# GLA and NSA token mixing on one core: four query tiles are projected last, the compressed keys and values are made there, and the output projection's weights go on in the projections' ring

## The chip, the cores and the metric

The kernel runs on one core of a Trainium2 chip. The metric is the device time of one launch in microseconds. Before the change three runs took 2660.86, 2664.34 and 2664.78 us, with a median of 2664.34.

## The reference

One decoder layer for a prompt of 256 tokens and 8 sequences of 8 new tokens, together T = 320 columns. Everything is float32 in and out. The part that the change touches is the token mixing between two feed-forward blocks:

```python
(gq, gk, gv, ga, gr, nq, kc, vc, ks, vs, kw, vw, ng) = jnp.split(h @ w_in, SPLIT_POINTS, axis=-1)
...
o_g, gla_s = gla_chunked(heads(gq, GLA_HEADS), heads(gk, GLA_HEADS), heads(gv, GLA_HEADS),
                         heads(log_a, GLA_HEADS), gla_s0)
o_g = head_rms_norm(o_g, gla_norm_g) * jax.nn.silu(heads(gr, GLA_HEADS).astype(f32))
q = rope(heads(nq, NSA_HEADS), qpos).reshape(B, T, NSA_KV, NSA_GROUP, NSA_HD)
...
k_cmp = compress(cmp_all[:, :, 0], cmp_pos[0], cmp_w1[0], cmp_w2[0])
v_cmp = compress(cmp_all[:, :, 1], cmp_pos[1], cmp_w1[1], cmp_w2[1])
o_c, p_c = cmp_attention(q, k_cmp, v_cmp, qpos)
o_s = sel_attention(q, qpos, idx, ok, slc_all[:, :, 0], slc_all[:, :, 1], n_sel)
o_w = window_attention(q, qpos, win_all[:, :, 0], win_all[:, :, 1], win_pos)
o_n = g[..., 0:1] * o_c + g[..., 1:2] * o_s + g[..., 2:3] * o_w
mix = jnp.concatenate([o_g.reshape(B, T, GLA_WIDTH), o_n.reshape(B, T, NSA_WIDTH)], axis=-1).astype(h.dtype)
return mix @ w_out, cmp_rows, slc_rows, win_all[:, -w_buf:], gla_s
```

GLA is a linear attention with 4 heads of 128 by 256 and a recurrent state per sequence. NSA has 16 query heads on 4 key/value heads and three branches, of which the compressed one attends to 15 compressed keys.

## The kernel before

The kernel is one instruction stream per engine, written by hand, in a row of blocks. A block ends at a barrier: no engine starts the next block before all have ended this one. The block of `front` (L851) projects the input, runs GLA and makes the compressed hidden layer; the block of `attention` (L1529) runs the three NSA branches and the output projection. Every large product is made from three float32r products: high times high, high times low, low times high. VectorE makes the high part of a weight (a cast) and the low part (a subtraction); the pair is called a split.

**Units, halves and the ring.** The input projection has 44 column tiles of 128, in the order of `UNITS` (L796): GLA keys and queries, 12 key/value tiles (`T_KV`), 8 query tiles (`T_NQ`), 8 GLA value tiles (`T_GV`), 8 gate tiles (`T_GR`). The step for one tile is unit u. Its weights come in two halves of 8 row blocks, numbered j = 2u and 2u + 1, through a ring: 4 raw buffers, 4 low buffers, 3 high buffers. Half j is loaded when half j - 4 has been used (`load_half`, L942), and split when half j - 3 has been used (`split`, L1037); TensorE then does 24 matmuls on it (`products`, L1352). In VectorE's row, the pass for u splits half 2u + 3, does the small work due at u, and splits half 2u + 4. A query tile's half is loaded by two transfers of 256 KB, another's by one of 512 KB.

**Work beside the units.** After the matmuls of unit u, TensorE does the spare jobs due at u (`spare_jobs`, L822; `make_spare`, L1384), which alternate between banks 6 and 7. A job waits until its bank has been freed by the one who reads it: ScalarE, or VectorE for `rope` (the sine part of a rotation, `by_sine`, L1083) and `ms` (the variance of a GLA head, L1102). GpSimd multiplies by the cosine and adds (L1282, L1289). The GLA tables at L811 say at which unit TensorE makes a head's outputs (`OUT_AT`), joins the states of the 8 sequences (`JOIN_AT`, 1 MB of state per head through two buffers), makes the outer products (`OUTER_AT`), at which VectorE updates the state (`STATE_AT`), and at which ScalarE takes the root of all variances (`AT_ROOT`, 44, behind the last unit). GpSimd multiplies a head's output by its norm and gate when the gate tile's unit is done (L1341).

**The seam.** `attention` begins with a prelude. VectorE finishes the inverse root of the variances (L661 to L667), TensorE makes the compressed keys (L1861) and the prompt's own compressed values (L1867), spreads the inverse roots (L1875), and scores the compressed keys (L1884). VectorE scales GLA's output with the spread roots (L2050), ScalarE makes its high part (L2188) and VectorE its low part (`g_lo`, L2068).

**The loop of steps.** There are 20 items (12 pieces of the prompt, 8 sequences) and 22 steps with a lag of 2. In step i TensorE scores item i (L1744 or L1754), transposes the probabilities of item i - 2 (L1793), does one unit of the output projection if the table `UNIT_AT` (L1600) has one, transposes a sequence's past keys if `KEYS_AT` has one, and makes the outputs of item i - 2 (L1817, L1825). ScalarE copies the transposed probabilities out of the banks in between (L2154). Step 1 also waits for the softmax of the compressed scores (`cmp_weights`, L2005) and transposes it (L1772); steps 0 and 1 also make the compressed values of the samples (`values`, L1888, L1999). VectorE's row in step i is: look at item i, weigh item i - 1, split, values, add a finished unit into x (L1996). The 16 GLA units of the output projection stand in the steps 2 to 21 except 8, 12, 16 and 18; 16 NSA units follow the loop. Their weights have a ring of their own, of the same depths, filled from the start of the block. SyncE issues all loads of the block in the order of a sorted table (L1701).

## Time and profile before

| | us |
|---|---|
| median of 3 runs (2660.86 to 2664.78) | 2664.34 |
| the profiled execution | 2661.39 |
| its span, from the first to the last instruction | 2659.2 |
| the front's last stage, 1382 to 1422: span, TensorE busy | 40.0, 38.7 |
| the seam, 1422 to 1462: span, TensorE busy | 40.0, 24.3 |
| the start of the loop with units, 1462 to 1500: span, TensorE busy | 38.0, 38.0 |

A profile is of one execution. Busy time of TensorE counts matmuls, which are pipelined, so that a busy stretch is not a stretch at full speed; the granted clock beside it tells the speed, as a share of 2.4 GHz. A row of the table of stages has the window, its length, the busy time and count of TensorE's matmuls and weight loads, VectorE, ScalarE and GpSimd, then the clock, the DMA share and GB/s. A row of a timeline has the start, the duration, the engine, the source line, the operation with its tiles (out<-in) and the count, and in brackets the idle time ahead of it and what ended that. A matmul in plain float32 is two records, so that 32 matmuls of the code are x64.

### The profile page before, as it was taken

How to read it: one execution, taken by the hardware profiler on the slowest of the kernel's cores; microseconds unless marked ns; L12 is line 12 of the kernel's file. 1: busy time of each engine (PE TensorE's matmuls, PEld its weight loads, DVE VectorE, ACT ScalarE, POOL GpSimd, SP SyncE). 2: the span in 40 equal slices, each digit the busy share in tenths (PEclk: the TensorE clock that was granted, in tenths of full speed). 3: DMA queues.
4: the chain of work that ended last, by engine and by line, in shares of the span. 5: the costliest groups of instructions: out<-in, count | busy, mean ns of one | idle time of the engine just before them, and what ended most of it. 6: DMA issues, size and time to landing. Idle time of an engine off the chain costs nothing. (4 is left out here: it accounts for less than half of the span.)

```text
span 2659.2 us, 43808 instructions
## 1 busy us (share of the span) xinstructions
PE 2589.4 (97%) x17593; PEld 2515.0 (95%) x17593; DVE 1552.9 (58%) x1525; ACT 368.5 (14%) x841; POOL 615.7 (23%) x473
## 2 busy tenths in 40 slices
PE   8999999999999999999997999899999999999997
PEld 7999999899999988999996889799999999999996
DVE  4556555455555576776446666755655555565566
ACT  2000000111000013222113550311000000000002
POOL 1320231023023320563123002332023113202331
PEclk9999999999999999999997999899999999999998
DMA  7557555454665553566554423454555465455542
GB/s 211 144 152 177 148 152 147 123 157 134 173 167 142 142 128 105 141 152 160 158 155 140 119 70 111 127 142 136 163 153 147 132 169 142 135 164 152 148 130 83
DMA packets 736193, 381.03 MB, mean 143 GB/s; under 512 B 66338, under 2 KB 730786, under 8 KB 735858
## 3 DMA queue, kind: packets, MB, share of 16 engines
q1 hardware_dynamic: 717328, 372.29, 51.5%
q10 hardware_dynamic: 18786, 7.67, 1.4%
q8 instruction: 51, 0.84, 0.1%
q14 instruction: 28, 0.23, 0.0%
HBM read 370.60 MB, written 13.38 MB: 144 GB/s over the span
## 5 line engine op out<-in xcount | busy, mean ns | idle before, releaser
L340 PE MATMUL banks<-xh_before,wh_before 128*128 128x320 f32 x1408 | 436.5, 310 | 2.1 <-ACT proj L599 2.1
L341 PE MATMUL banks<-xl_before,wh_before 128*128 128x320 f32 x1408 | 435.7, 309 | 0.0
L342 PE MATMUL banks<-xh_before,wl_before 128*128 128x320 f32 x1408 | 435.7, 309 | 0.0
L340 PE MATMUL banks<-xh_after,wh_after 128*128 128x320 f32 x1376 | 426.0, 310 | 3.3 <-DVE wl_after L377 3.3
L342 PE MATMUL banks<-xh_after,wl_after 128*128 128x320 f32 x1376 | 425.9, 310 | 0.0
L341 PE MATMUL banks<-xl_after,wh_after 128*128 128x320 f32 x1376 | 425.8, 309 | 0.0
L631 POOL TENSOR_TENSOR proj<-proj 128x320 f32<-128x320 f32 x88 | 126.3, 1435 | 1293.3 <-ACT proj L601 1293.3
L375 DVE CAST wh_before<-raw 128x2048 fp32r<-128x2048 f32 (+1 forms) x152 | 164.6, 1083 | 311.5 <-PE banks L342 308.6
L377 DVE TENSOR_TENSOR wl_after<-raw,wh_after 128x2048 fp32r<-128x2048 f32 (+1 forms) x152 | 337.8, 2222 | 5.2
L377 DVE TENSOR_TENSOR wl_before<-raw,wh_before 128x2048 fp32r<-128x2048 f32 (+1 forms) x152 | 337.7, 2222 | 5.2
L375 DVE CAST wh_after<-raw 128x2048 fp32r<-128x2048 f32 (+1 forms) x151 | 163.9, 1086 | 283.7 <-PE banks L342 282.3
L340 PEld LDWEIGHTS banks<-xh_before,wh_before 128*128 128x128 f32 x1408 | 264.9, 188 | 2.7 <-ACT proj L599 2.3
L341 PEld LDWEIGHTS banks<-xl_before,wh_before 128*128 128x128 f32 x1408 | 264.9, 188 | 0.2 <-issue 0.2
L342 PEld LDWEIGHTS banks<-xh_before,wl_before 128*128 128x128 f32 x1408 | 264.8, 188 | 0.0
L340 PEld LDWEIGHTS banks<-xh_after,wh_after 128*128 128x128 f32 x1376 | 258.9, 188 | 3.5 <-issue 3.5
L341 PEld LDWEIGHTS banks<-xl_after,wh_after 128*128 128x128 f32 x1376 | 258.9, 188 | 0.0
L342 PEld LDWEIGHTS banks<-xh_after,wl_after 128*128 128x128 f32 x1376 | 258.9, 188 | 0.0
L1355 PE MATMUL banks<-xh_before,half_hi 128*128 128x320 f32 x696 | 220.9, 317 | 0.0
L1357 PE MATMUL banks<-xh_before,half_lo 128*128 128x320 f32 x704 | 218.9, 311 | 0.0
L340 PE MATMUL banks<-ffn_hh,wh_after 128*128 128x320 f32 x704 | 218.0, 310 | 0.9 <-POOL ffn_hl L636 0.9
L340 PE MATMUL banks<-ffn_hh,wh_before 128*128 128x320 f32 x704 | 217.9, 309 | 0.0
L342 PE MATMUL banks<-ffn_hh,wl_before 128*128 128x320 f32 x704 | 217.5, 309 | 0.0
(304 smaller groups left out, 4539.7 us busy)
## 6 DMA issues: line engine op xcount, KB each, us to landing
raw<-in_w_ffn_in SPq DMA_DIRECT2D x176, 1024.0 KB, 5.9
raw<-in_w_ffn_out SPq DMA_DIRECT2D x128, 704.0 KB, 4.8
half_raw<-in_w_in SPq DMA_DIRECT2D x72, 512.0 KB, 4.0
half_raw<-in_w_in SPq DMA_DIRECT2D x32, 256.0 KB, 3.8
out_raw<-in_w_out SPq DMA_DIRECT2D x16, 512.0 KB, 4.0
out_raw<-in_w_out SPq DMA_DIRECT2D x64, 128.0 KB, 3.0
proj<-in_cache_cmp_kv ACTq DMA_DIRECT2D x64, 64.0 KB, 4.7
state<-in_state_gla SPq DMA_DIRECT2D x4, 1024.0 KB, 6.0
```

What stands on the lines that cost most here:

```text
L340: pe.matmul(out, L.wh[a][:, w], hi[:, k], start=(k == 0), stop=False)
L341: pe.matmul(out, L.wh[a][:, w], lo[:, k], start=False, stop=False)
L342: last = pe.matmul(out, L.wl[a][:, w], hi[:, k], start=False, stop=(k == nk - 1))
L375: dve.tensor_copy(L.wh[a][:, 0:n], L.raw[a][:, 0:n]).then_inc(L.hi[a], 1)
L377: dve.tensor_tensor(L.wl[a][:, 0:n], L.raw[a][:, 0:n], L.wh[a][:, 0:n].bitcast(F32), ALU.subtract).then_inc(L.split[a], 1)
L631: pool.tensor_tensor(hid, gate, up, ALU.mult).then_inc(product, 1)
L1355: pe.matmul(out, whi[j][:, c], L.xh[:, k], start=(k == 0), stop=False)
L1357: return pe.matmul(out, wlo[j % 4][:, c], L.xh[:, k], start=False, stop=(k == KD - 1))
```

## The change

The query tiles 4 to 7 move from the middle of `UNITS` to its end, so that GLA's value and gate tiles come four units earlier (24 to 39), and the query tiles are units 40 to 43. GLA's tables move with them, two units to a head: outputs at 27, 29, 31, 33, states through three buffers. The ropes of the last four query tiles come one unit behind their tile and not two, with their products in the key/value tiles 0 to 3; the last one stands behind the last unit.

What the prelude of `attention` did becomes spare jobs of the front, or table entries: compressed keys at 35, own values at 39, the samples' values at 38 to 41, the root at 38, the inverse root on VectorE and its spread on TensorE at 39, the scaling of GLA's output on VectorE at 41 and 42, its high part on ScalarE one unit later, its low part on VectorE two units later. The weights of the output projection continue the ring of the front: halves 88 to 91 are loaded and 88 to 90 split in the front, and output unit 0 runs as the front's last work on TensorE, in bank 7.

In the loop `UNIT_AT` holds units 1 to 15 in the steps 1, 2, 3, 4, 6, 7, 9, 10, 12, 13, 15, 17, 19, 20 and 21; VectorE adds a unit first and then splits the half three further on. SyncE's table has half 4 first and the others from half 5 on one step behind the unit that frees them.

The diff, cut. Of the front: the tables, SyncE, VectorE, ScalarE.

```diff
 UNITS = [T_GK + i for i in range(4)] + [T_GQ + i for i in range(4)] + [T_KV + i for i in range(12)] + \
-        [T_NQ + i for i in range(8)] + [T_GV + i for i in range(8)] + [T_GR + i for i in range(8)]
+        [T_NQ + i for i in range(4)] + [T_GV + i for i in range(8)] + [T_GR + i for i in range(8)] + \
+        [T_NQ + i for i in range(4, 8)]
...
-ROPE_AT = {UNIT_OF[t] + 2: r for r, t in enumerate(ROPED)}
+EARLY = 10
+ROPE_AT = {UNIT_OF[t] + (2 if r < EARLY else 1): r for r, t in enumerate(ROPED)}
...
-OUT_AT = {31: 0, 34: 1, 37: 2, 40: 3}
-JOIN_AT = {31: (0, 0, 5), 32: (0, 5, 10), 33: (0, 10, 16), 34: (1, 0, 5), 35: (1, 5, 10), 36: (1, 10, 16),
...
+OUT_AT = {27: 0, 29: 1, 31: 2, 33: 3}
...
+AT_K_CMP, AT_V_OWN = 35, 39
+VALUES_AT = {38: 0, 39: 1, 40: 2, 41: 3}
+AT_ROOT, AT_SPREAD = 38, 39
+SCALE_AT = {41: 0, 42: 4}
...
             def load_half(j):
+                if j >= 4:
+                    sp.wait_ge(w_used, j - 3)
+                if j >= 2 * NU:
+                    n = j - 2 * NU
+                    sp.dma_start(raw[j % 4][:].rearrange("p (k n) -> p k n", n=P), gla_rows[:, :, n * P:(n + 1) * P]
+                                 ).then_inc(w_in[j % 4], 16)
+                    return
...
-                    if j < 2 * NU:
+                    if j < 2 * NU + 4:
                         load_half(j)
...
-            for u in range(NU + 1):
-                if u and 2 * u + 3 < 2 * NU:
+            for u in range(NU + 2):
+                if u and 2 * u + 3 < 2 * NU + 3:
                     split(2 * u + 3)
...
+                if u == AT_SPREAD:
+                    dve.wait_ge(rooted, 1)
+                    inverse_root(dve, L.o_var, L.o_r, L.o_t, o_step, 0)
+                if u - 1 == AT_V_OWN:
+                    own_values()
+                if u - 1 in VALUES_AT:
+                    sample_values(VALUES_AT[u - 1])
+                if u in SCALE_AT:
+                    scale_gla(SCALE_AT[u])
+                if u - 2 in SCALE_AT:
+                    low_gla(SCALE_AT[u - 2])
...
-                    for n in range(2):
-                        freed(act, ("s_prompt", n))
                     for h in range(GH):
...
+                    act.activation(hid_heads[:], L.hid[1][:, NB].unsqueeze(2).to_broadcast([P, KV, G, NC]), ACT.Copy
+                                   ).then_inc(spread_out, 1)
+                if u - 1 in SCALE_AT:
+                    first = SCALE_AT[u - 1]
+                    for n in range(2):
+                        freed(act, ("s_prompt", n))
+                    for n in range(first, first + 4):
+                        act.wait_ge(o_done, n + 1)
+                        act.activation(g_high[:, n], og[:, n], ACT.Copy).then_inc(g_hi_made, 1)
```

TensorE at the end of the front; then `attention`: the tables, SyncE's table, TensorE, VectorE.

```diff
+                if u == AT_SPREAD:
+                    pe.wait_ge(o_step, 4)
+                    pe.wait_ge(o_taken, 2 * GH)
+                    pe.wait_ge(st_made, NB * GH)
+                    for h in range(GH):
+                        row = slice(32 * h, 32 * h + 1)
+                        pe.matmul(bank[2 + h][:, 0:T], L.cst[row, K_RESET + 1:K_RESET + 1 + P], L.o_r[row],
+                                  start=True, stop=True).then_inc(o_spread, 1)
+            make_spare(("rope", len(ROPED) - 1))
+
+            pe.wait_ge(spare_free[1], sum(m % 2 for m in job_no.values()))
+            pe.wait_ge(w_lo, 2 * NU + 1)
+            for k in range(KH):
+                pe.wait_ge(g_lo_made, k + 1)
+                c, out = slice(k * P, (k + 1) * P), bank[7][:, 0:T]
+                pe.matmul(out, whi[2 * NU][:, c], g_high[:, k], start=(k == 0), stop=False)
+                pe.matmul(out, whi[2 * NU][:, c], g_low[:, k], start=False, stop=False)
+                mm = pe.matmul(out, wlo[2 * NU % 4][:, c], g_high[:, k], start=False, stop=(k == KH - 1))
+            mm.then_inc(w_used, 1)
...
-    unit_step = [s for s in range(2, NI + LAG) if s not in (8, 12, 16, 18)]
-    assert len(unit_step) == KD
+    unit_step = [0, 1, 2, 3, 4, 6, 7, 9, 10, 12, 13, 15, 17, 19, 20, 21]
+    assert len(unit_step) == KD and NI + LAG == 22
     UNIT_AT = {s: n for n, s in enumerate(unit_step)}
...
-    SPLIT_AT = {max(s - 2, 0) if n != 1 else 1: n for n, s in enumerate(unit_step)}
...
-            order += [(0.1 * j - 2 if j < 4 else unit_time[j - 4] + 0.6, "half", j) for j in range(NU)]
+            order += [(unit_time[j - 4] + (0.6 if j > 4 else -1), "half", j) for j in range(4, NU)]
...
             def unit(j):
                 out = bank[unit_bank(j)][:, 0:T]
...
-                hi, lo, there = (g_hi, g_lo, g_lo_made) if j < KD else (n_hi, n_lo, n_lo_made)
-                pe.wait_ge(w_lo, j + 1)
-                if j:
-                    pe.wait_ge(w_added, j if j < KD else j - 1)
-                else:
-                    pe.wait_ge(v_done, 4)
+                hi, lo = (g_hi, g_lo) if j < KD else (n_hi, n_lo)
+                J = J0 + j
+                pe.wait_ge(w_lo, J + 1)
+                pe.wait_ge(w_added, j if j < KD else j - 1)
                 for k in range(KH):
-                    if j % KD == 0:
-                        pe.wait_ge(there, k + 1)
+                    if j == KD:
...
                     c = slice(k * P, (k + 1) * P)
-                    pe.matmul(out, whi[j % 3][:, c], hi[:, k], start=(k == 0), stop=False)
-                    pe.matmul(out, whi[j % 3][:, c], lo[:, k], start=False, stop=False)
-                    mm = pe.matmul(out, wlo[j % 4][:, c], hi[:, k], start=False, stop=(k == KH - 1))
+                    pe.matmul(out, whi[J][:, c], hi[:, k], start=(k == 0), stop=False)
+                    pe.matmul(out, whi[J][:, c], lo[:, k], start=False, stop=False)
+                    mm = pe.matmul(out, wlo[J % 4][:, c], hi[:, k], start=False, stop=(k == KH - 1))
                 mm.then_inc(w_used, 1)
...
-            for a in range(2):
-                mm = pe.matmul(bank[0][a * HD:(a + 1) * HD, 0:NQ * 2 * NC], L.cmp_w2[:, 0],
-                               L.hid[0][:, :, a:KV:2, :], start=True, stop=True)
-            mm.then_inc(k_ready, 1)
...
-            pe.wait_ge(o_step, 4)
-            for h in range(GH):
-                row = slice(32 * h, 32 * h + 1)
-                pe.matmul(bank[4 + h][:, 0:T], L.cst[row, K_RESET + 1:K_RESET + 1 + P], L.o_r[row],
-                          start=True, stop=True).then_inc(o_spread, 1)
...
             def split(j):
-                dve.wait_ge(w_in[j % 4], landed[j])
-                if j >= 3:
-                    dve.wait_ge(w_used, j - 2)
-                dve.tensor_copy(whi[j % 3][:], raw[j % 4][:]).then_inc(w_hi, 1)
-                dve.wait_ge(w_hi, j + 1)
...
             def add(j):
                 x = x_again[:, j % KD]
-                dve.wait_ge(w_used, j + 1)
-                dve.wait_ge(rebuilt, KD)
+                dve.wait_ge(w_used, J0 + j + 1)
+                dve.wait_ge(rebuilt, min(j + 1, KD))
...
                 if i == 0:
-                    for n in range(KH):
-                        dve.wait_ge(g_hi_made, n + 1)
-                        dve.tensor_tensor(g_lo[:, n], proj[:, T_GV + n], g_hi[:, n].bitcast(F32), ALU.subtract
-                                          ).then_inc(g_lo_made, 1)
...
-                if i in SPLIT_AT:
-                    split(SPLIT_AT[i])
...
                 if i in UNIT_AT:
                     add(UNIT_AT[i])
+                    split(UNIT_AT[i] + 3)
```

On VectorE, in the front's pass for unit 39 (after) and at the start of `attention` (before). `half_hi` and `half_lo` are the parts of a split weight, `proj` holds here the variances and their root, `v_small` the samples' values. Before:

```order
L1097 SCALAR_TENSOR_TENSOR state_2800<-state_2800,decay_samples,banks 128x256 x4
L1106 TENSOR_SCALAR proj<-banks 32x320
L939 UNCONDITIONAL_BRANCH
L1918 UNCONDITIONAL_BRANCH
L661 RECIPROCAL proj<-proj 128x320
L663 TENSOR_TENSOR proj<-proj 128x320
L665 SCALAR_TENSOR_TENSOR proj<-proj 128x320
L667 SCALAR_TENSOR_TENSOR proj<-proj 128x320
L2031 TENSOR_REDUCE own_head<-cst 128x8
L2035 COPY k_cmp<-banks 128x18x15
```

After:

```order
L1081 CAST half_hi_2769<-half_raw_2762 128x1024
L1083 TENSOR_TENSOR half_lo_2766<-half_raw_2762,half_hi_2769 128x1024
L661 RECIPROCAL proj<-proj 128x320
L663 TENSOR_TENSOR proj<-proj 128x320
L665 SCALAR_TENSOR_TENSOR proj<-proj 128x320
L667 SCALAR_TENSOR_TENSOR proj<-proj 128x320
L1175 COPY v_small<-banks 15x512
L1081 CAST half_hi_2770<-half_raw_2763 128x1024
L1083 TENSOR_TENSOR half_lo_2767<-half_raw_2763,half_hi_2770 128x1024
```

The inverse root has moved from the first work of the attention block to a place between two splits of the front, with the first value copy behind it.

On VectorE at the end of the front's block: `gla_lo` is the low part of GLA's output, `proj<-banks,cst` the sine part of a rope. Before:

```order
L1041 CAST half_hi_2769<-half_raw_2764 128x1024
L1043 TENSOR_TENSOR half_lo_2768<-half_raw_2764,half_hi_2769 128x1024
L1097 SCALAR_TENSOR_TENSOR state_2800<-state_2800,decay_samples,banks 128x256 x4
L1106 TENSOR_SCALAR proj<-banks 32x320
L1097 SCALAR_TENSOR_TENSOR state_2800<-state_2800,decay_samples,banks 128x256 x4
L1106 TENSOR_SCALAR proj<-banks 32x320
L939 UNCONDITIONAL_BRANCH
```

After:

```order
L1128 TENSOR_TENSOR proj<-banks,cst 128x320
L1187 TENSOR_TENSOR gla_lo<-proj,gla_hi 128x320 x4
L1081 CAST half_hi_2769<-half_raw_2763 128x1024
L1083 TENSOR_TENSOR half_lo_2767<-half_raw_2763,half_hi_2769 128x1024
L1128 TENSOR_TENSOR proj<-banks,cst 128x320
L1187 TENSOR_TENSOR gla_lo<-proj,gla_hi 128x320 x4
L1128 TENSOR_TENSOR proj<-banks,cst 128x320
L969 UNCONDITIONAL_BRANCH
```

Where two state updates ended the block, a split, the sine parts of three ropes and eight subtractions end it now.

On TensorE across the seam, from the end of the front to the first transposed probabilities. `gla_sq` are squares of GLA's output, `cmp_hid` and `cmp_w` the hidden layer and second weight of the compression. Before:

```order
L1435 MATMUL banks<-gla_sq,cst 32x320 x2
L1441 MATMUL banks<-proj,k_tok 128x256 x4
L939 UNCONDITIONAL_BRANCH
L1725 UNCONDITIONAL_BRANCH
L1861 MATMUL banks<-cmp_hid_57,cmp_w_61 64x270 x2
L1867 MATMUL banks<-cmp_w_61,cmp_hid_heads 120x64 x2
L1875 MATMUL banks<-proj,cst 128x320 x4
L1884 MATMUL banks<-k_cmp,proj 128x15 x32
L1744 MATMUL banks<-proj 128x128 x8
L1896 MATMUL banks<-cmp_w_61,cmp_hid_58 15x64 x16
L1744 MATMUL banks<-proj 128x128 x8
L1772 MATMUL banks<-cst,scores_cmp 120x128 x4
```

After (the last three rows of output unit 0 and the first three of unit 1 stand for 24 each):

```order
L1667 MATMUL banks<-gla_hi,half_hi_2770 128x320
L1668 MATMUL banks<-gla_lo,half_hi_2770 128x320
L1669 MATMUL banks<-gla_hi,half_lo_2765 128x320
L969 UNCONDITIONAL_BRANCH
L1848 UNCONDITIONAL_BRANCH
L1977 MATMUL banks<-k_cmp,proj 128x15 x32
L1865 MATMUL banks<-proj 128x128 x16
L1892 MATMUL banks<-cst,scores_cmp 120x128 x4
L1967 MATMUL banks<-gla_hi,half_hi_2771 128x320
L1968 MATMUL banks<-gla_lo,half_hi_2771 128x320
L1969 MATMUL banks<-gla_hi,half_lo_2766 128x320
```

Four preparations are gone from between the barrier and the scores; output unit 0 stands ahead of the barrier, and unit 1 behind the transposed softmax of step 1.

## Rows read from the trace of the kernel before

**Rows 1.** The page, part 1: busy time, share, count of each engine.

```profile
PE 2589.4 (97%) x17593; PEld 2515.0 (95%) x17593; DVE 1552.9 (58%) x1525; ACT 368.5 (14%) x841; POOL 615.7 (23%) x473
```

**Rows 2.** Waits of TensorE: line and releaser; us in total, times, longest.

```profile
PE banks L1817 <- ACT probs_turned L2154: 4.7, 4, 1.2
...
PE banks L1487 <- DMA state<-in_state_gla: 1.3, 1, 1.3
PE banks L1855 <- DVE x_again L1996: 1.1, 1, 1.1
```

**Rows 3.** Stages: window, length, busy us (count) by engine, clock, DMA share, GB/s.

```profile
1382.00:1422.00 40.00, 38.73 (x245) 34.43 (x244) 14.64 (x25) 3.85 (x8) 9.33 (x9) 0.96 0.44 132
1422.00:1462.00 40.00, 24.26 (x214) 20.99 (x213) 30.77 (x54) 18.00 (x66) 17.01 (x21) 0.66 0.54 153
1462.00:1500.00 38.00, 38.00 (x327) 34.12 (x325) 26.29 (x58) 20.25 (x76) 0.00 (x0) 1.00 0.42 119
```

**Rows 4.** Timeline of TensorE at the seam: start, us, line, operation, count, idle ahead.

```profile
1419.35 1.26 PE L1435 MATMUL banks<-gla_sq,cst 128*32 128x320 f32 x4
1420.55 1.99 PE L1441 MATMUL banks<-proj,k_tok 128*128 128x256 f32 x8
1425.31 0.68 PE L1861 MATMUL banks<-cmp_hid,cmp_w 128*64 128x270 f32 x4 [2.77 <-PEq L939]
...
1430.60 1.45 PE L1875 MATMUL banks<-proj,cst 1*128 1x320 f32 x8 [4.05 <-DVE proj L667]
1431.98 7.01 PE L1884 MATMUL banks<-k_cmp,proj 64*128 64x15 f32 x64
...
1440.82 3.50 PE L1896 MATMUL banks<-cmp_w,cmp_hid 128*15 128x64 f32 x32
...
1451.36 1.11 PE L1772 MATMUL banks<-cst,scores_cmp 128*120 128x128 f32 x4 [5.95 <-DVE scores_cmp L2028]
...
1461.25 1.09 PE L1793 MATMUL banks<-cst,probs 128*128 128x128 f32 x8 [1.49 <-ACT past_keys_turned L2144]
1462.21 0.38 PE L1855 MATMUL banks<-gla_hi,out_hi 128*128 128x320 f32 x1
...
1465.76 0.61 PE L1817 MATMUL banks<-probs_cmp_turned,v_block 120*128 120x128 f32 x4
```

**Rows 5.** Timelines of ScalarE and of VectorE at the seam.

```profile
1424.54 0.47 ACT L1242 ACTIVATE proj<-proj 128x320 f32<-128x320 f32 x1
...
1425.31 2.15 DVE L661 RECIPROCAL proj<-proj 128x320 f32<-128x320 f32 x1 [4.16 <-PEq L939]
...
1443.68 3.29 DVE L2068 TENSOR_TENSOR gla_lo<-proj,gla_hi 128x320 fp32r<-128x320 f32 x8
...
1450.64 0.66 DVE L2028 TENSOR_TENSOR scores_cmp<-scores_cmp,cmp_stat 128x480 f32<-128x480 f32 x1
...
1453.20 1.29 DVE L2002 COPY v_small<-banks 15x512 f32<-15x512 f32 x2
```

**Rows 6.** SyncE's issues at the seam; transfer sizes and us to landing from the page.

```profile
1430.99 0.66 SPq L1670 DMA_DIRECT2D past_rows_k<-in_cache_slc_kv  x1
...
1451.00 5.69 SPq L1695 DMA_DIRECT2D gate_rows<-gate_scratch  x16
...
half_raw<-in_w_in SPq DMA_DIRECT2D x72, 512.0 KB, 4.0
```

**Rows 7.** The stage table around a low clock behind the join's wait.

```profile
1388.00:1392.00 4.00, 4.00 (x21) 3.60 (x21) 1.92 (x2) 0.00 (x0) 2.45 (x3) 0.68 0.29 69
```

**Rows 8.** Last root step, ns min/median/max; GpSimd's timeline at the seam.

```profile
L667 DVE SCALAR_TENSOR_TENSOR proj<-proj x4: 491/492/1031, 1002.0 to 2640.1; 128x320 f32<-128x320 f32 x4
...
1425.57 6.50 POOL L2093 TENSOR_TENSOR x_again<-xh_before,xl_before 128x320 f32<-128x320 f32 x7
```

**Rows 9.** What ended VectorE's idle time ahead of projection splits: us, times.

```profile
  DMA half_raw<-in_w_in: 65.7, 48
```

313 lines of the change are left out of this document (161 added, 152 removed).

## The prediction

> **What bounds the kernel now.** I read the busy shares of the page first: TensorE is busy 97% of the span [rows 1], so time can only come out of the places where it idles or runs slowly. The list of what TensorE waits for and the table of stages show where the change reaches one: of the 40 us from 1422 to 1462, the seam between the projections and the attention loop, TensorE is busy 24.3 us at a mean granted clock of 0.66, while the stages on either side are at 0.96 and 1.00 [rows 3]. A granted clock of 0.5 is 1.2 GHz, 1.0 is 2.4 GHz. The timeline of the seam [rows 4] gives the chain. The last matmul of the front ends at 1422.54 (1420.55 + 1.99). All engines start the attention block together at 1425.3, 0.3 us behind ScalarE's square root, which ends at 1425.01 [rows 5]: a barrier. Then TensorE waits 4.05 us for VectorE's inverse root, scores the 15 compressed keys in 64 matmuls (7.01 us, to 1438.99), waits 5.95 us for their softmax, and comes to the first transposed probabilities at 1461.25. The first output unit starts only at 1462.21. Inside the loop four steps have no unit to stand over ScalarE's copy, for 4.7 us together, and unit 15 waits 1.06 us for an addition [rows 2].
>
> I sum against this execution, 2661.39 us with a span of 2659.2. It lies 2.95 below the median of the three runs (2664.34), and I give back about a third of that at the end.
>
> **(a) From the start of the attention block to the compressed scores.** Before: 1425.31 to 1438.99, 13.7 us. Inverse root, compressed keys, own values, spread and scaling leave this stretch; the 64 score matmuls alone remain. They took 7.01 at the low clock [rows 3, 4]; at the full clock half of that, 3.5, is the floor. TensorE comes from a wait and one unit, so I take 5.5. Change -8.2, between -6.7 and -10.2.
>
> **(b) From the scores to the first transposed probabilities.** Before: 22.3 us, a chain through VectorE and ScalarE. The compressed softmax ends at 1451.30 [rows 5], 12.3 after the scores. The eight subtractions of GLA's low part leave it (3.29 [rows 5]), but ScalarE's exponents of the first item, which ran beside them, now hold part of that time: I take 2.3 off, between 0 and 3.3. Behind the softmax VectorE loses two value copies (1.29 [rows 5]) and gains the addition of unit 0, priced like one of the eight 0.41 subtractions up to 0.5: -0.8. Unit 1, now placed here, takes 3.6, up to twice that at the low clock, beside a chain of 9 us, so it is free; without that cover it costs its length. Change -3.1, between -0.8 and -4.1.
>
> **(c) The loop.** A unit takes 3.55 (1462.21 to 1465.76 [rows 4]). Units 0 and 1 leave the steps from 2 on: -7.1. The table now has six steps without a unit (5, 8, 11, 14, 16, 18) where four stood: two more stalls at 4.7/4 = 1.2 each, +2.4, and as much again if the two that also transpose keys stall twice. The addition now stands ahead of the split, so the 1.06 of unit 15 goes [rows 2]. On SyncE the weights of half 5 stand behind the past keys, the past values and the 16 gate rows. That train took from 1430.99 to 1456.69 [rows 6]; started 3 us after the block's start, it ends 28.7 in, and half 5 lands 4.0 later [rows 6]. VectorE then stalls 3 to 4 us in step 2, but TensorE asks for its result only in step 4: at nothing, with 1 to 2 us to spare. Change -5.8, between -8.2 and -3.
>
> **(d) The front, work and waits that are known.** TensorE gains the compressed keys (0.68 [rows 4]) and own values (priced alike), the spread (1.45 at the low clock, 0.8 to 1.45, I take 1.0), four value jobs (3.50 for two at the low clock [rows 4], so 3.5 to 7.0 for four, I take 3.6) and unit 0 (3.55): +9.5. ScalarE's root is no longer last: -2.5 of the 2.8 between 1422.54 and 1425.3. GLA's fourth state is loaded two units earlier against its join, so the 1.27 wait [rows 2] goes, and with it the low clock behind it (0.68 from 1388 to 1392 [rows 7], worth 4 x 0.32 = 1.3). Change +4.4.
>
> **(e) New waits in the front.** First, at unit 39. The second value job needs the spare bank that VectorE frees with the first value copy, and that copy now stands behind a split (1.9 from 1451.30 to 1453.20 [rows 5]) and the inverse root. The root is 2.15 for the reciprocal [rows 5] and three steps of 0.49 alone, or 1.03 [rows 8] when GpSimd adds beside them, as it did at the seam. From the middle of unit 39 that is 1.9 + 3.8 to 5.2 + 0.65 = 6.4 to 7.8; TensorE gets there after 3.55 (the second half of a projection, 24 matmuls as in an output unit) + 0.6. Wait 2.3 to 3.7; I take 3.0, and 2.4 for a low clock behind it, by the 1.3 of rows 7, perhaps twice. Queued behind the waiting value job are the spread and unit 40; behind the root on VectorE stand splits that TensorE needs a unit later.
> Second, at the end. Of the four query tiles ropes 12 and 13 come behind the last unit: on TensorE two matmul pairs, each half of the 1.26 in rows 4, no new work. But unit 0 now waits for bank 7, which VectorE frees only behind four low-part subtractions and the split of half 90, and for four more subtractions; the barrier waits for GpSimd's last addition (6.50/7 = 0.93 [rows 8]). On VectorE from the last unit's end: up to 1 left over, split 1.9, sine 0.5, subtractions 1.7 to 4, sine 0.5, then GpSimd 0.9: 5.6 to 8.8, and the switch 0.3. TensorE's own work there is 1.2 + 3.55 + 0.3. New time 0.9 to 4.0; I take 2.9. The joins and outer products stand closer together in units 27 to 34, so the low clock may come once more or once less: 0, plus or minus 2. Change +8.3, between +3 and +13.
>
> Sum: -8.2 - 3.1 - 5.8 + 4.4 + 8.3 = **-4.4 us**, that is 2657.0 against the profiled execution, and 2658 for the median.
>
> One rule speaks against (e). The row of the last root step shows 0.49 in most places and 1.03 where GpSimd was adding [rows 8]. The Trainium skill, GPSIMD Engine Reference, section 1, Specifications, says the SBUF interfaces are shared with VectorE and that instructions with two SBUF inputs contend. By that rule, the low-part subtractions beside the rope additions would run at half speed and (e) would be 2 us larger; by the 0.41 of rows 5, taken while GpSimd was idle, it would be 1 us smaller. The trace agrees with the rule at the seam; no row shows these subtractions beside a rope.
>
> **The rivals.** *VectorE keeps up* (faster). Its waits in the tail are short, the scores run at the full clock, and no step stalls twice: (a) -10.2, (b) -3.5, (c) -7, (d) +4.4, (e) +4, together -12.3, so 2649. For it: VectorE was busy only 14.6 of 40 us in the last front stage [rows 3]. Against it: the root and the value copy stand in one queue, and TensorE's arrival is fixed. Chance 0.17.
> *VectorE becomes the bound of units 39 to 43* (slower). Each unit then holds two splits, 3.8, and about 2.7 of new work, out of 7.1 to 8.5. The query tiles come in two loads per half, and while such projection weights were split VectorE sat waiting for them 48 times for 65.7 us, 1.4 each [rows 9]. A wait in front of a split can't be used for the work behind it. If two such waits per unit are not absorbed over units 40 to 43, the tail slips by 2 to 3 a unit, about 8, and unit 0 and the scores run at the low clock (3.5 + 1.5 on top): -4.4 + 8 + 3.5 = +7, so 2668. It decides from the point where the last unit's end to the barrier is longer than some 15 us. Chance 0.15.
> *The change doesn't bring what it says*: the softmax of the compressed scores is still alone on the path, TensorE idles in front of it as before, and what left the seam comes back as waits in the front: -4.4 + 3 to 5, about 0, 2661. For it: 5.95 us of the old idle are exactly this wait. Chance 0.13.
>
> **How the numbers follow.** The forecast, -4.4 with its own range of -9 to 0 (2652 to 2661), has 0.55. A measurement of this kernel tells about 0.2% from no change, 5.3 us. Of the forecast's 0.55 I put 0.24 below -5.3 and the rest within; with the rivals that is faster 0.41, same 0.44, slower 0.15. The range reaches from the faster rival's 2649 less 2 to the slower one's 2668 plus 1.
>
> **What would show it.** Right: all engines enter the attention block some 12 us later than before, the scores end 4 to 6 behind that, and 18.5 to 20 later the first probabilities are transposed; TensorE waits 2 to 4 us at unit 39 for a bank that a value copy frees, and 2 to 3 in front of output unit 0; six stalls of 1.2 in the loop. Wrong: a tail beyond 15 us, a clock of 0.5 over the whole of unit 0 and the scores, a wait of TensorE on the splits of halves 5 and 6, or the 1.27 for the state still there.

## The result and the profile after

Over 14 runs the changed kernel takes 2668.73 us in the median (2665.44 to 2674.99), the kernel before, beside it, 2663.45 us (2658.44 to 2666.51). The medians are 5.3 us apart, where -4.4 us was forecast; the ratio of the runs is 1.0029 with a 95% interval of 1.0020 to 1.0037, which is 5.3 to 9.9 us. The profiled execution took 2674.45 us with a span of 2672.6, 13.4 more than the span before. It lies 5.7 above the median of its kernel, and the profile before 2.1 below its own, so the pair of profiles shows more than the medians do. The executions of one kernel differ in where TensorE's clock falls, as the profiles below show. From part 1 of the page after, which answers to [rows 1]:

```profile
PE 2602.6 (97%) x17593; PEld 2525.7 (95%) x17593; DVE 1558.5 (58%) x1525; ACT 369.3 (14%) x842; POOL 616.6 (23%) x473
```

TensorE has the same 17593 matmuls and is busy 13.2 us longer (2602.6 against 2589.4). The time did not go into new idle. Next, what TensorE waits for after (line and releaser; us in total, times, longest), which answers to [rows 2]:

```profile
PE banks L1892 <- DVE scores_cmp L2101: 8.4, 1, 8.4
PE banks L1931 <- ACT probs_turned L2195: 4.7, 4, 1.2
PE banks L1902 <- ACT probs_turned_small L2205: 2.8, 2, 1.4
PE banks L1667 <- DVE proj L1128: 2.8, 1, 2.8
PE banks L1560 <- DVE v_small L1175: 2.7, 1, 2.7
PE banks L1909 <- ACT past_keys_turned L2185: 1.4, 1, 1.4
```

The softmax of the compressed scores is waited for 8.4 us (L1892), two loop steps stall on `probs_turned_small` (L1902) beside the four on `probs_turned` that there were, and the two forecast waits are there: 2.7 behind unit 39 (L1560) and 2.8 in front of output unit 0 (L1667). The wait for the state's load is gone. Now stages by their clock (columns as in [rows 3]): first the units with GLA's outputs, joins and outer products in the kernel before, then the same of the changed kernel, its units 39 and 40, the front's end, and a piece of the loop.

```profile
1300.00:1400.00 100.00, 98.73 (x667) 92.06 (x666) 46.81 (x64) 12.34 (x30) 16.50 (x17) 0.97 0.52 144
```

```profile
1260.00:1360.00 100.00, 100.00 (x624) 91.51 (x625) 39.27 (x56) 12.52 (x30) 10.02 (x12) 0.88 0.47 135
1400.00:1416.00 16.00, 13.11 (x89) 11.65 (x88) 9.04 (x13) 0.88 (x2) 2.59 (x3) 0.79 0.33 68
1440.00:1450.00 10.00, 6.78 (x35) 5.55 (x34) 7.53 (x11) 0.44 (x1) 4.51 (x6) 0.83 0.19 54
1540.00:1556.00 16.00, 14.59 (x80) 13.20 (x80) 6.01 (x18) 7.35 (x26) 0.00 (x0) 0.68 0.25 77
```

In 100 us TensorE did 667 matmuls before and 624 after, busy without a gap in the latter, at a mean clock of 0.97 against 0.88. What a stretch loses to the low clock is its length times one minus the granted clock: 3 us before, 12 after, 3.4 around unit 39 (16 x 0.21), 5.1 in the loop piece (16 x 0.32). The timeline of TensorE shows what stood ahead of one fall; here unit 29's small work and the start of unit 30, in the changed kernel:

```profile
1281.92 0.49 PE L1539 MATMUL banks<-cst,proj 128*128 128x128 f32 x3
1282.24 0.39 PE L1600 MATMUL banks<-gla_att,proj 128*128 128x128 f32 x2
...
1284.59 1.95 PE L1612 MATMUL banks<-q_samples,state 128*128 128x8 f32 x16
1286.48 1.82 PE L1625 MATMUL banks<-v_samples,k_one 32*128 32x256 f32 x8
1288.23 0.64 PE L1464 MATMUL banks<-xh_before,half_hi 128*128 128x320 f32 x1
...
1289.19 0.47 PE L1464 MATMUL banks<-xh_before,half_hi 128*128 128x320 f32 x1
```

From 1281.92 to 1288.2 TensorE did the transposes of a value tile, a head's outputs, eight joins (8 moving columns each, x16 records) and an outer product. None of them waits. The outer product takes 1.82 us where it takes 1.13 at the full clock, and the matmul of unit 30 at 1289.19 takes 0.47 where it takes 0.31: the clock is at its lower level, 1.2 GHz, and stays there to about 1294. The same follows at 1263, 1314 and 1341. Then the seam, TensorE and below it VectorE ("turned" in the text and in names is transposed):

```profile
1400.05 0.53 PE L1553 MATMUL banks<-cmp_w,cmp_hid_heads 128*120 128x64 f32 x4
1403.30 1.89 PE L1560 MATMUL banks<-cmp_w,cmp_hid 128*15 128x64 f32 x16 [2.72 <-DVE v_small L1175]
1405.11 1.45 PE L1658 MATMUL banks<-proj,cst 1*128 1x320 f32 x8
...
1439.89 1.55 PE L1517 MATMUL banks<-proj,cst 128*128 128x320 f32 x4
...
1444.27 0.64 PE L1667 MATMUL banks<-gla_hi,half_hi 128*128 128x320 f32 x1 [2.82 <-DVE proj L1128]
...
1449.69 3.75 PE L1977 MATMUL banks<-k_cmp,proj 64*128 64x15 f32 x64 [0.32 <-PEq L969]
...
1464.83 1.10 PE L1892 MATMUL banks<-cst,scores_cmp 128*120 128x128 f32 x4 [8.37 <-DVE scores_cmp L2101]
...
1473.67 1.09 PE L1909 MATMUL banks<-cst,probs 128*128 128x128 f32 x8 [1.41 <-ACT past_keys_turned L2185]
```

```profile
1398.67 2.15 DVE L661 RECIPROCAL proj<-proj 128x320 f32<-128x320 f32 x1
...
1402.56 0.69 DVE L1175 COPY v_small<-banks 15x512 f32<-15x512 f32 x1
...
1438.91 3.04 DVE L1187 TENSOR_TENSOR gla_lo<-proj,gla_hi 128x320 fp32r<-128x320 f32 x4
...
1444.13 3.03 DVE L1187 TENSOR_TENSOR gla_lo<-proj,gla_hi 128x320 fp32r<-128x320 f32 x4
...
1463.53 1.25 DVE L2101 TENSOR_TENSOR scores_cmp<-scores_cmp,cmp_stat 128x480 f32<-128x480 f32 x1
```

The first value copy starts at 1402.56 behind the inverse root (from 1398.67), and TensorE's next value job stands at 1403.30 behind it. At the end, four low-part subtractions take 3.04 us and four more 3.03; output unit 0 starts at 1444.27 and the scores at 1449.69, 3.75 us long at the full clock ([rows 4]: 7.01). VectorE's last step of the compressed softmax takes 1.25 us (1463.53) and took 0.66 before [rows 5]. GpSimd's second row of additions for x, before and then after, shows what ran beside it:

```profile
1434.83 7.44 POOL L2093 TENSOR_TENSOR x_again<-xh_before,xl_before 128x320 f32<-128x320 f32 x9
```

```profile
1456.43 7.82 POOL L2136 TENSOR_TENSOR x_again<-xh_before,xl_before 128x320 f32<-128x320 f32 x9
```

Before, they ended at 1442.3, ahead of the softmax; after, they run to 1464.3, beside it.

Between the places that both kernels have, the spans compare as follows.

| us | before | after | difference | forecast |
|---|---|---|---|---|
| first unit's first matmul to last unit's end | 410.6 | 431.6 | +21.0 | |
| last unit's end to the scores' start | 12.6 | 9.6 | -2.9 | |
| the scores | 7.0 | 3.8 | -3.3 | |
| together, (a) + (d) + (e) | 430.2 | 445.0 | +14.8 | +4.5 |
| scores' end to the first turned probabilities, (b) | 22.3 | 20.2 | -2.0 | -3.1 |
| from there to the block's end, (c) | 200.4 | 200.9 | +0.5 | -5.8 |

### The profile page after: what moved, and what is told of

It is laid out like the page before. It is cut to its first block and busy times, and to the rows that moved or that the text cites. A ratio compares the mean times of both kernels' runs of the same rounds, so it can differ in the third digit from the quotient of the medians.

```text
span 2672.6 us, 43814 instructions
## 1 busy us (share of the span) xinstructions
PE 2602.6 (97%) x17593; PEld 2525.7 (95%) x17593; DVE 1558.5 (58%) x1525; ACT 369.3 (14%) x842; POOL 616.6 (23%) x473
## 5 line engine op out<-in xcount | busy, mean ns | idle before, releaser
L1465 PE MATMUL banks<-xl_before,half_hi 128*128 128x320 f32 x696 | 219.2, 315 | 0.0
```

The costliest lines, as they stand in the source:

```text
L1465: pe.matmul(out, whi[j][:, c], L.xl[:, k], start=False, stop=False)
```

## Experiments

Runs are told as median and ratio to the kernel before, with the 95% interval, each beside runs of the kernel before on the same chip. A gain is against the changed kernel's 2668.7 where nothing else is said. The ratios have about 0.1% to either side, so two of these kernels that are less than some 0.14% apart (4 us) are not told apart by their times alone.

**The joins left out of both kernels.** Both kernels skip the matmuls of seven sequences out of eight:

```diff
                     c, q = i // NB, i % NB
+                    if q < NB - 1:
+                        continue
```

> The changed kernel with 14 of the 16 joins of each GLA head left out (56 of 64; the sequences' states then miss in GLA's output). At the full clock that is 56 x 0.24 = 13.7 us of narrow matmuls less, a row behind a unit falls from 4.8 to 6 us to 3 to 4 us. Theory P (the narrow rows, closer together than before, cost the clock): the 11.9 us lost in the front's units 27 to 34 go too, about 2668.7 - 13.7 - 8 to 12 = 2643 to 2647, and the difference to the kernel before with the same joins left out falls from +6 to between -4 and 0. Rival D (the clock has another cause): the stretches stay, 2655, and the difference to the kernel before stays at +6.

> The kernel before with 14 of the 16 joins of each GLA head left out (the sequences' states then miss in GLA's output). 13.7 us of work less at the full clock and at most the 3.4 us lost behind the units of heads 2 and 3, so 2645.5 to 2649 on both theories. It is the other half of the comparison with the changed kernel without these joins.

The changed kernel took 2648.08 us (0.9949, 0.9931 to 0.9967; four runs), the kernel before 2649.56 (0.9950, 0.9934 to 0.9967; four runs). The difference of 0.29% between the two is gone (-0.01%, with about 0.25 to either side, which is only just enough to tell it from 0.29). The same 100 us, of the changed kernel and of the kernel before:

```profile
1255.00:1355.00 100.00, 100.00 (x668) 90.54 (x667) 54.72 (x77) 14.15 (x35) 19.25 (x17) 1.00 0.63 180
```

```profile
1295.00:1395.00 100.00, 96.64 (x632) 89.15 (x631) 49.94 (x67) 13.49 (x33) 19.45 (x18) 0.97 0.57 163
```

The changed kernel is at 1.00 where it was at 0.88. (The 0.97 of the kernel before holds its wait for a state, TensorE busy 96.64.) Theory P said 2643 to 2647 for the changed kernel; 2648 is 1 us over, but the sign of the comparison is P's.

**The joins moved, all other work the same.** Three dealings, first coarse, between the two halves of the next unit:

```diff
                     mm.then_inc(w_used, 1)
+                    if j == 2 * u:
+                        if u - 1 in JOIN_AT:
+                            join(*JOIN_AT[u - 1])
+                        if u - 1 in OUTER_AT:
+                            outer(*OUTER_AT[u - 1])
```

> The changed kernel with one thing moved: the joins and outer products of a GLA head, which stood in one row behind the matmuls of a unit, stand between the two halves of the next unit. The work is the same. Theory P (packing): the front lost 11.9 us to a low clock in four stretches (1262, 1287, 1314 and 1342 us) against 3.4 us before, because a head's outputs, 8 joins and an outer product now stand in one row of 4.8 to 6 us of narrow matmuls behind one unit. Then all four go and the kernel gets 8 to 12 us faster, about 2658 to 2661. Rival D: the low clock came with the value and gate tiles standing earlier (their loads, the states' transfers, VectorE's work), wherever the narrow matmuls stand. Then the four stretches stay and the time stays within 2 us of 2668.7.

It took 2668.23 us (1.0022, 1.0011 to 1.0033): no gain that the measurement can tell. The stage table shows why neither expectation fits.

```profile
1260.00:1360.00 100.00, 100.00 (x666) 91.96 (x666) 45.30 (x65) 13.07 (x32) 10.85 (x13) 0.95 0.50 143
```

The clock lost 5 us here and not 12. This execution, at 2669.31 us, is 5.1 shorter than the profiled one of the changed kernel, with 1.7 more lost behind unit 39, 1.1 more at the scores and the same 5.1 in the loop; the medians don't confirm a gain. The row was shorter, not gone.

```diff
-JOIN_AT = {27 + 2 * h + n: (h, 8 * n, 8 * n + 8) for h in range(4) for n in range(2)}
+JOIN_AT = {27 + 2 * h + n: (h, 4 * n, 4 + 12 * n) for h in range(4) for n in range(2)}
```

> The changed kernel with the 16 joins of a head dealt 4 and 12 to its two units and not 8 and 8. The row of narrow matmuls behind a unit with a head's outputs falls from about 5.9 to 4.9 us, the length that the kernel before had at 1318 us without a low clock; the row behind the other unit grows from 4.8 to 5.8 us. Theory P: the low clock follows the length of the row, so the stretches behind the outputs go and new ones may come behind the other units; the time is between 2658 and 2668. Rival D: the four stretches stay where they are, 2668.7 within 2.

2668.74 us (1.0019, 1.0010 to 1.0029): nothing gained. The falls came behind the units with 12 joins too (1272, 1299, 1327, 1354), seven of 1.7 us and 0.88 over the same 100 us as in the changed kernel. Dealing otherwise between two rows moved the falls and left their sum.

```diff
                     for k in range(j % 2 * KH, j % 2 * KH + KH):
                         mm = products(j, k)
...
+                        if thin:
+                            what, of = thin.pop(0)
+                            what(*of)
```

Here `thin` holds the 8 joins and the two pairs of outer products of the unit before, and one of them follows each row block (3 wide matmuls). First on the changed kernel and on the kernel before:

> The changed kernel with one thing moved: the joins and outer products of a unit are dealt out one by one behind the row blocks of the next unit. The work is the same. Theory P: the 11.9 us of low clock of units 27 to 34 go, about 4 us come back as narrow matmuls between wide ones (e10_fine had 420.9 us from the first to the last unit and e7_earlier 427.3): 2668.7 - 6 = 2663, about the kernel before. Rival: with VectorE and GpSimd as late as they are in the changed kernel the gain is waited off behind unit 39 and in front of output unit 0: 2666 to 2669.

> The kernel before with its joins and outer products dealt out in the same way. Theory P (what the change lost is that these rows came closer together): the kernel before has only 3.4 us of low clock there to gain and pays the same 4 us of narrow matmuls between wide ones: 2661 to 2665 against 2662, no gain. With this dealing in both, the changed kernel is then 1 to 3 us faster than the kernel before or equal, where it was 5 to 7 slower. Rival: dealing the narrow matmuls out gains as much here as in the changed kernel, 2656 to 2658; then the rows cost both alike, and the change's loss has another cause.

The changed kernel took 2667.57 us (1.0016, 1.0007 to 1.0026), the kernel before 2661.81 (0.9998, 0.9986 to 1.0010).

```profile
1260.00:1360.00 100.00, 100.00 (x671) 86.56 (x670) 46.00 (x65) 12.96 (x31) 12.21 (x14) 1.00 0.51 144
1394.00:1406.00 12.00, 9.39 (x55) 8.34 (x56) 4.99 (x8) 0.00 (x0) 2.37 (x2) 0.72 0.22 44
```

```profile
1300.00:1400.00 100.00, 99.15 (x667) 88.38 (x666) 47.66 (x64) 12.34 (x30) 16.66 (x18) 1.00 0.51 144
```

The clock is at 1.00 in both, with 671 and 667 matmuls in 100 us where the changed kernel had 624. The kernel before gains nothing, as P said: it had 3 us of low clock there and pays 3.9 for the dealing (411.1 us at the full clock from the first unit to the last unit's end, 407.2 without). In the profiles the changed kernel has P's 6 us: 11.9 us of low clock come back and 5.3 are paid for the dealing (421.6 against 416.3 at the full clock). In the median it gains only 1.2 us, by the ratios 0.13% (3.5 us), with as much to either side. Its wait at unit 39 (clock 0.72 in the second row) and the fall in the loop stay. The time is in the rival's range, but of its mechanism little shows: the wait in front of output unit 0 is 3.39 and not 2.82 us, so 0.6 us was waited off.

**VectorE's waits.** Three edits on the changed kernel.

```diff
-                if u == AT_SPREAD:
+                if u == AT_SPREAD + 1:
                     pe.wait_ge(o_step, 4)
```

and on VectorE the value copy ahead of the inverse root:

> The changed kernel with VectorE's first copy of the samples' values ahead of the inverse root and not behind it, and TensorE's spread of the root one unit later (behind unit 40). Theory V: the 2.7 us that TensorE waits behind unit 39 go, and with them the low clock in unit 40 (8.74 instead of 7.30 us): 3 to 4 us faster, about 2665. Rival: VectorE has the same work in the same row, so the wait comes back behind unit 40 or in front of output unit 0: 0 to 1 us faster.

2666.82 us (1.0011, 1.0001 to 1.0020), a gain of 1.9 in the median and of 4.8 (0.18%) by the ratios, so the time doesn't decide between theory and rival. In the profile the wait behind unit 39 is gone and the clock holds there, but the one in front of output unit 0 is the same, and in this execution the scores took 4.65 us:

```profile
1438.55 1.56 PE L1517 MATMUL banks<-proj,cst 128*128 128x320 f32 x4
1442.93 0.64 PE L1667 MATMUL banks<-gla_hi,half_hi 128*128 128x320 f32 x1 [2.82 <-DVE proj L1128]
```

```diff
-AT_ROOT, AT_SPREAD = 38, 39
-SCALE_AT = {41: 0, 42: 4}
+AT_ROOT, AT_SPREAD = 37, 38
+SCALE_AT = {40: 0, 41: 4}
...
-                if 2 * u + 4 < 2 * NU + 3:
+                if 2 * u + 4 < 2 * NU + 2:
                     split(2 * u + 4)
```

with the spread one unit behind `AT_SPREAD` as above and `split(2)` at the start of the attention block:

> The changed kernel with the root, the inverse root, the scaling, the high and the low part of GLA's output one unit earlier on ScalarE and VectorE (the spread stays behind unit 39), and the split of half 90 moved from the front's end to the start of the attention block, where VectorE waits for the compressed scores. Theory V: the wait behind unit 39 (2.7 us) goes with the low clock in unit 40 (1.4 to 3.4), and output unit 0 no longer waits 2.8 us for VectorE; the tail from the last unit's end to the scores is 6 to 7.5 us and not 9.6: 6 to 9 us faster in all, 2660 to 2663. Rival: VectorE is the bound of units 39 to 43, the same work a unit earlier makes TensorE wait for splits there, and the tail stays: 2666 to 2669.

2661.55 us (0.9996, 0.9986 to 1.0006): 7.2 us faster than the changed kernel and level with the kernel before. Theory V holds. TensorE behind unit 39 and at the front's end:

```profile
1401.44 0.53 PE L1553 MATMUL banks<-cmp_w,cmp_hid_heads 128*120 128x64 f32 x4
1401.91 1.07 PE L1560 MATMUL banks<-cmp_w,cmp_hid 128*15 128x64 f32 x16
1402.90 0.82 PE L1658 MATMUL banks<-proj,cst 1*128 1x320 f32 x8
...
1438.25 0.42 PE L1667 MATMUL banks<-gla_hi,half_hi 128*128 128x320 f32 x1 [1.07 <-DVE proj L1128]
...
1442.36 3.81 PE L1977 MATMUL banks<-k_cmp,proj 64*128 64x15 f32 x64 [0.32 <-PEq L969]
```

Own values, sample values and spread follow each other without a wait, output unit 0 waits 1.07 us and not 2.82, and from the last unit's end to the scores it is 6.6 us and not 9.6. The three parts are 2.7 us of wait, 3.4 of clock and 3.1 of tail, 9.2 in this pair of executions; the medians are 7.2 apart. `e3_spread` shows the wait and its clock apart from the rest; which of the edits shortened the tail was not taken apart.

Output unit 0 in the loop and not in the tail:

```diff
-                if UNIT_AT.get(i):
+                if i in UNIT_AT:
                     unit(UNIT_AT[i])
```

> The changed kernel with output unit 0 taken out of the end of the front and put into step 0 of the loop, ahead of TensorE's 8.4 us wait for the softmax of the compressed scores; with it the second half of GLA's low part goes to the start of the attention block and the split of half 90 behind that softmax. Theory T: the tail from the last unit's end to the barrier shrinks from 9.6 to about 4.2 us, and the unit is covered by the wait: 5 us faster, about 2663.5. Rival: the softmax moves back by the four low-part subtractions in front of it on VectorE, or half 4 comes late, and the seam gives 3 us or more back: 2 us faster or less.

2672.00 us (1.0039, 1.0025 to 1.0053), 3.3 slower in the median, with intervals that overlap; the 5 us of gain did not come. The tail shrank as expected, from 9.6 to 5.4 us. TensorE, then VectorE:

```profile
1445.27 7.01 PE L1971 MATMUL banks<-k_cmp,proj 64*128 64x15 f32 x64 [4.01 <-PEq L969]
...
1454.11 0.63 PE L1961 MATMUL banks<-gla_hi,half_hi 128*128 128x320 f32 x1
```

```profile
1445.27 4.40 DVE L2098 TENSOR_TENSOR gla_lo<-proj,gla_hi 128x320 fp32r<-128x320 f32 x4 [2.71 <-PEq L969]
```

With nothing to do TensorE idles 4.0 us at the barrier, and the scores behind it take 7.01 us as in the kernel before: that is 3.3 of the 4.2 given back. The stretch from the scores to the first turned probabilities is 21.3 and not 20.2 us, and the loop 198.0 where it is 196.0 without a fall of the clock, with a new wait of 1.9 for ScalarE's copy of the past keys; so the rest of the gain went, and 2 us more. The first matmul of unit 0 takes 0.63, the low clock again, and four low-part subtractions take 4.40 us beside GpSimd's additions. Output unit 0 in the tail was not only work moved, it held the clock for the scores: in the twelve profiles with the unit ahead of them they take 3.75 to 4.88 us, in the four without it 7.01.

**The loop.**

```diff
-    unit_step = [0, 1, 2, 3, 4, 6, 7, 9, 10, 12, 13, 15, 17, 19, 20, 21]
+    unit_step = [0, 1, 2, 3, 4, 5, 6, 7, 9, 11, 13, 15, 17, 19, 20, 21]
```

> The changed kernel with the loop's steps without an output unit at 8, 10, 12, 14, 16 and 18 and not at 5, 8, 11, 14, 16 and 18: units 5 to 8 stand in the steps 5, 6, 7, 9, unit 9 in step 11. Theory L: steps 5 and 11 also hold a sequence's turn and a transposition of past keys, TensorE waits 1.4 us there and falls to the low clock for 10 to 12 us in some executions (5.1 us lost at 1542 here, none at 1498). Without them 0.5 us of waits and on average about 2.5 us of low clock go: 2665 to 2667, and no low clock between the first turned probabilities and the NSA units. Rival: the loads of halves 5 to 9 come too late for units one step earlier, or the stalls come at the new steps with the same low clock: 2668 to 2671.

2670.18 us (1.0028, 1.0017 to 1.0039): no gain, in the rival's range. The six stalls now are all on L1931:

```profile
PE banks L1931 <- ACT probs_turned L2195: 7.1, 6, 1.2
```

Its loop took 196.0 us without a fall of the clock. But the loop of `n1_after_few`, `e3_spread`, `e7_earlier`, `e10_fine` and `e11_seam`, with the steps as changed, is 196.0 too, and in the profiles of the changed kernel, `e1_halves`, `e2_uneven` and `f1_after_fine` it is 200.8, with 5.1 us of low clock behind step 5 or 11. So the fall behind these steps comes in some executions, and that other steps are proof against it one profile can't show.

```diff
                 if i == 1:
+                    unit(1)
                     turn("cmp")
```

with the addition of unit 0 at the block's start and `split(3)` behind the first weighing, on `e7_earlier`:

> The kernel with GLA's root, scaling and parts one unit earlier (e7_earlier, 2661.5 us) with output unit 1 ahead of the wait for the compressed softmax in step 1 (8.5 us of idle TensorE) and not behind it, the addition of unit 0 at the start of the attention block, and the split of half 91 behind the weighing of the first item. Theory S: the first turned probabilities come 3 to 4 us earlier, since VectorE's split (1.9 us) and unit 1 (3.6 to 4.7 us) no longer stand between the softmax and them: 2657 to 2659. Rival: ScalarE's copy of the past keys and VectorE's weighing hold that place anyway, the split of half 91 comes late for unit 3: 2660 to 2662.

2659.40 us (0.9992, 0.9981 to 1.0003), 2.1 faster than `e7_earlier` in the median, less than the intervals can tell. The profile does show the gain: the wait for the softmax is 4.07 and not 8.5 us, and the scores' end to the first turned probabilities 17.8 and not 21.1:

```profile
1454.52 1.11 PE L1892 MATMUL banks<-cst,scores_cmp 128*120 128x128 f32 x4 [4.07 <-DVE scores_cmp L2102]
...
1461.10 1.10 PE L1909 MATMUL banks<-cst,probs 128*128 128x128 f32 x8 [0.74 <-ACT past_keys_turned L2190]
```

**Together.** The coarse and the fine dealing on `e7_earlier`:

> The kernel with GLA's root, scaling and parts one unit earlier (e7_earlier: 2661.5 us, 11.9 us lost to the low clock in seven stretches of 1.7 from 1264 to 1362) with the joins and outer products between the halves of the next unit, as in e1_halves. Theory P: in the profile of e1_halves three of the seven stretches were left there, so 3.4 to 7 us go: 2655 to 2658. Rival: moved to the middle the narrow rows are still near enough to each other for the low clock in other executions, as the 0.5 us that e1_halves gained in the median speak for: 2660 to 2662.

> The kernel with GLA's root, scaling and parts one unit earlier (e7_earlier, 2661.5 us) with the 8 joins and the outer product of a unit dealt out one by one behind the row blocks of the next unit, 0.24 to 0.5 us of narrow matmuls between 0.45 us of wide ones. Theory P in its strong form (it is the length of a narrow row that counts): no row but the outputs with their transposition, 2.8 us, is left, all seven stretches go, 2649 to 2653. Rival (it is the narrow work in a whole unit that counts, wherever it stands): the seven stretches stay or become more, 2661 or up to 5 us slower.

Coarse: 2659.34 us (0.9995, 0.9982 to 1.0007), 2.2 less than `e7_earlier` in the median, between its two expectations, and level with it by the ratios. Fine: 2656.24 us (0.9982, 0.9970 to 0.9994), 5.3 less. The same 100 us of `e7_earlier` and of the fine one:

```profile
1260.00:1360.00 100.00, 100.00 (x629) 91.84 (x628) 39.26 (x56) 13.39 (x33) 9.95 (x12) 0.88 0.49 141
```

```profile
1260.00:1360.00 100.00, 100.00 (x671) 86.77 (x671) 46.00 (x65) 12.99 (x32) 11.89 (x14) 1.00 0.51 145
```

All seven falls are gone, 0.88 became 1.00 and 629 matmuls 671. From the first unit to the last unit's end it takes 420.9 us for 427.3. So 12 us of clock came back at a price of about 5 in narrow matmuls between wide ones, and the strong form of P, which had no such price, expected too much (2649 to 2653).

> The three edits that gained, together: GLA's root and parts one unit earlier (e7_earlier, 2661.5 us), the joins and outer products dealt out one by one (e10_fine, 2656.2), output unit 1 ahead of the compressed softmax (e11_seam, 2659.4). If they are independent, 2661.5 - 5.3 - 2.1 = 2654 us, which is 0.3% under the kernel before. Rival: TensorE comes to the tail earlier than VectorE and GpSimd can follow, so that the gain of the front is waited off in front of output unit 0: 2656 to 2658.

2655.20 us (0.9977, 0.9968 to 0.9986): 0.23% under the kernel before. It and `e10_fine` are the two that do all the work and are under it by more than their interval. The sum of the parts gave 2654, so they are independent within about 1 us, as far as these intervals tell.

## Why the prediction was wrong

**What held.** Work and waits came as forecast in their sum. With the low clock of the front's units (3.4 us before, 15.3 after) and of the loop (0 and 5.1) taken off, the units come to 416.3 against 407.2 us, +9.1; the stretch from there to the scores' end is -6.2, (b) -2.0, and the loop, at 196.0, -4.4. The sum is -3.5 against the forecast -4.4, or against -5.5 if the forecast's own clock terms (+2.4 and -1.3) are taken off too: within 2 us. Of the signs that the prediction gave, the first failed: the attention block begins 24 us later and not 12. The others came: the scores end 4.1 us behind that, the first probabilities are turned 20.2 us later, TensorE waits 2.7 and 2.8 us, and six steps stall. No sign of being wrong was met; the list had none for a clock that falls while TensorE is busy. Point by point:

(a) The scores came 3.75 long, at the full clock, where 5.5 had been taken, because output unit 0 stood ahead of them: -9.9 and not -8.2, inside the range; `e4_unit0` shows that without that unit they take 7.01.

(b) -2.0, inside the range. ScalarE's copy of the past keys ends last there, 1.41 us of wait after and 1.49 before [rows 4], behind unit 1 and its low clock; "beside a chain of 9 us, so it is free" was wrong by some 2 us, as `e11_seam` measured. The softmax came 11.3 us behind the scores where 10 had been forecast: its steps that read two tiles ran beside GpSimd's additions for x, the last one for 1.25 us and not 0.66. The forecast had no term for that.

(c) The stalls are 4.7 and 2.8, against the 2.4 taken for two more, and the 1.06 went. Without a fall of the clock the loop is 4.4 shorter, 1.4 less than forecast; the stalls are 0.4 of that, the rest is open. Half 5 cost TensorE nothing.

(e) The wait at unit 39 is 2.72 (forecast 3.0) with 3.4 of low clock (2.4). (The 3.8 taken for the inverse root is 3.6 by its own terms, 2.15 + 3 x 0.49; it took 3.9.) The tail is 9.6 and not 7.9: the eight low-part subtractions took 6.07 us, most of it beside GpSimd's rope products and additions, and 4.9 us of it behind the last unit's end, where 1.7 to 4 had been taken. This is the rule that spoke against (e), the Trainium skill's GPSIMD Engine Reference, section 1, Specifications (SBUF interfaces shared with VectorE, contention with instructions that have two SBUF inputs). The trace agrees: 0.76 us each against 0.41 alone [rows 5], and the tail came out 1.7 longer, near the 2 that the prediction gave for this case.

**What failed** is the term at the end of (e), "the low clock may come once more or once less: 0, plus or minus 2", with the 1.3 that (d) took as a gain. I had seen two falls of 1.7 behind joins in the kernel before and read the one of [rows 7] as the consequence of a wait. The other one had no wait ahead of it; its joins, and a wide matmul at the lower level behind them, in the kernel before:

```profile
1362.15 1.95 PE L1487 MATMUL banks<-q_samples,state 128*128 128x8 f32 x16
...
1365.66 0.47 PE L1355 MATMUL banks<-xh_before,half_hi 128*128 128x320 f32 x1
```

In the profile of the changed kernel four falls came, and seven in each of the six variants that leave these rows in place or deal their joins 4 and 12 (`e2_uneven`, `e3_spread`, `e4_unit0`, `e5_steps`, `e7_earlier`, `e11_seam`), each time with 11.9 us in all. None was behind a wait: TensorE was busy 100.00 of 100 us. Term (d)/(e) was mis-sized by 8.5 + 1.3 = 9.8 us in the profiled execution. That it is these rows, and their closeness, the traces show in two comparisons: without the joins the falls and the difference between the kernels go (`n1_after_few`, `n2_before_few`); with them dealt out the falls go (`f1_after_fine`, `e10_fine`), and the kernel before, which gave three units to a head and not two, gains no time from it (`f2_before_fine`). The second fall that I did not foresee is the loop's, 5.1 us in four profiles, none in seven, 1.7 in two; why it comes in some executions is open. The two are 9.8 + 5.1 = 14.9 of the 17.8 us between -4.4 and the +13.4 of the spans; the tail is 1.7 more.

The falls behind unit 39 and in the loop had a wait ahead of them (2.7 and 1.4 us), those behind the joins had none. The Trainium skill, TensorE: Matmul & The Clock Gate, Part 1, HAM oscillation, tells of a clock that falls in each turn of a loop whose compute is shorter than its wait for a DMA. The first two agree with it in that a wait stood ahead, for another engine and not for a DMA; in the loop the same wait of 1.4 us stands in other profiles without a fall. The falls behind the joins are another case.

How much of the 5.3 us in the medians belongs to which cause is known less well than in one execution. Taking VectorE's lateness away gave 7.2 us in the medians and 0.33% by the ratios. Dealing the rows out gave 5.3 us on top of that and 1.2 on the changed kernel alone; by the ratios these two are alike, 0.14% and 0.13% (3.7 and 3.5 us), with about as much to either side. The granted clock of every run tells more. A run's span times one minus its mean granted clock is what it lost to the low clock; as a mean over the runs:

| us lost to the low clock | rows as they stand | dealt out | given back, 95% |
|---|---|---|---|
| the kernel before | 34.9 (18 runs) | 31.4 (10, `f2_before_fine`) | 3.5, 2.7 to either side |
| the changed kernel | 40.4 (14) | 32.8 (10, `f1_after_fine`) | 7.6, 3.7 |
| `e7_earlier` | 35.6 (10) | 25.2 (10, `e10_fine`) | 10.4, 3.4 |

(Low clock under a wait is counted too, in both columns; the kernel before has 34.4 to 36.0 in its other groups of runs.) So the rows cost the changed kernels 7.6 and 10.4 us of clock over all runs and the kernel before 3.5, and the profiles' 11.9 and 3.4 are no chance of one execution; the price of the dealing, 4 to 5 us, is why the times gain less. What the rows add to the difference between the two kernels is then 4 to 7 us, with some 4 to either side.

**The rivals.** "VectorE becomes the bound of units 39 to 43" gave 2668, and 2668.7 was measured, but not by its mechanism: from the last unit's end to the barrier it is 9.3 us, not 15, the splits didn't hold TensorE up, and the scores were at the full clock; only the first part of output unit 0 was at the lower one. The time was hit by a case that didn't happen, and by a sum that took 3.5 us of the 3.5 + 1.5 it names for the low clock (with both it is 2670, beyond the range). Its chance, 0.15, was too small because I had no case for the clock at all. "What left the seam comes back in the front" had the direction, and the compressed softmax is waited for alone, 8.4 us. The range, 2647 to 2669, held the time at its very edge, by luck: its upper end came from that rival.

## What to carry to other kernels

Count the narrow matmuls of a stretch, not only its waits, before moving work closer together: with no gap in its records TensorE can still fall to half its clock, and the wide matmuls behind the row pay for it. Dealt out one by one between wide ones the same narrow work keeps the clock, at a price of its own (here 4 to 5 us), so it pays only where the falls cost more. Work that is moved to the end of a block is worth more than its length if it holds the clock for what follows, and instructions of VectorE that read two tiles should not stand there beside GpSimd's additions (0.76 us each and not 0.41, 1.25 and not 0.66).
